# Splitting each weight unit in one piece instead of two on GpSimd

### Which function is being tuned?

```python
def conv_ffn(xn, w_up, conv_w, w_down):
    up = xn @ w_up
    a, g = jnp.split(up, 2, axis=-1)
    a = causal_dwconv(a, conv_w)
    return (jax.nn.silu(a) * g) @ w_down
...
            x = x + short_conv_mixer(xn, a_w_in[l], a_conv[l], a_w_out[l])
...
                kvf = h @ w_kvf
...
            qg = xn @ b_w_qg[j]
...
            x = x + o @ b_w_out[j]
        xn = rmsnorm(x, ffn_norm[l])
        x = x + conv_ffn(xn, ffn_w_up[l], ffn_conv[l], ffn_w_down[l])
...
        proj = h @ w_in[l]
...
        x = x + merged @ w_out[l]
        h2 = _rms_norm(x, norm_ffn_g[l])
        gu = h2 @ w_ffn_in[l]
        ff_gate, ff_up = gu[..., :D_FF_2], gu[..., D_FF_2:]
        x = x + (jax.nn.silu(ff_gate) * ff_up) @ w_ffn_out[l]
```

### Which lines change?

The loop over the two halves is gone: one multiply covers all tiles of a unit and one subtract follows it. The semaphore between the two counts one for each unit instead of two, and the one that frees RAW and lets TensorE start (split_done) is still raised once for each unit, by the subtract.

```diff
-                        for h, (k0_, k1) in enumerate(((0, 4), (4, nk))):
-                            hi = pool.tensor_scalar(WH[s][:, k0_:k1, :], RAW[s][:, k0_:k1, :], 1.0, 1.0, ALU.mult, ALU.mult)
-                            hi.then_inc(high_done, 1)
-                            pool.wait_ge(high_done, p.unit(i, j) * 2 + (h + 1))
-                            lo = pool.tensor_tensor(WL[s][:, k0_:k1, :], RAW[s][:, k0_:k1, :],
-                                                    WH[s][:, k0_:k1, :].bitcast(F32), ALU.subtract)
-                            if h:
-                                lo.then_inc(split_done, 1)
+                        pool.tensor_scalar(WH[s][:, 0:nk, :], RAW[s][:, 0:nk, :], 1.0, 1.0, ALU.mult, ALU.mult).then_inc(high_done, 1)
+                        pool.wait_ge(high_done, p.unit(i, j) + 1)
+                        pool.tensor_tensor(WL[s][:, 0:nk, :], RAW[s][:, 0:nk, :], WH[s][:, 0:nk, :].bitcast(F32),
+                                           ALU.subtract).then_inc(split_done, 1)
```

### Where does the old version spend its time?

How to read it: one execution, slowest core, us unless ns; L and a number is a source line. 1 busy time by engine, 2 the same in 40 slices (tenths; PEclk the granted TensorE clock), 3 DMA queues, 4 the chain that set the end, 5 groups by cost and what they waited for, 6 DMA issues and landing times.

```text
span 2253.0 us, 30102 instructions
## 1 busy us (share of the span) xinstructions
PE 2153.2 (96%) x10839; PEld 1791.8 (80%) x10847; DVE 1003.9 (45%) x1610; ACT 433.0 (19%) x874; POOL 1505.5 (67%) x1615
## 2 busy tenths in 40 slices
PE   6999999999799999999999989998789999999999
PEld 4888888888698878888888768878767888888887
DVE  5565655511456665655531264445663234222201
ACT  2002111100333352211100252213122112111000
POOL 4788888878544447888867654435243878777674
PEclk9999999999999999999999999999899999999999
DMA  3333333223222222333323312213121333333232
GB/s 120 102 103 103 93 102 94 88 84 107 86 76 77 83 86 75 94 101 94 91 78 103 106 48 62 61 47 85 38 56 49 108 96 94 95 101 93 74 99 79
DMA packets 366712, 193.25 MB, mean 86 GB/s; under 512 B 6416, under 2 KB 363120, under 8 KB 366624
## 3 DMA queue, kind: packets, MB, share of 16 engines
q1 hardware_dynamic: 363168, 186.67, 28.6%
q10 hardware_dynamic: 3456, 5.40, 0.8%
HBM read 189.91 MB, written 2.13 MB: 85 GB/s over the span
## 4 chain that ended last, share of the span: by engine, by line
PE 85%; DVE 10%; ACT 3%; issue 1%; POOL 0%; ACTq 0%; DMA 0%; DVEq 0%; POOLq 0%
PE PS L480 21%; PE PS L481 21%; PE PS L482 21%; PE PS L743 2%; PE PS L727 2%; PE PS L744 2%; PE PS L745 2%; PE PS L728 2%; PE PS L729 2%; PE PS L628 1%; PE PS L630 1%; PE PS L629 1%; DVE PROB L1599 1%; PE PS L806 1%; PE PS L940 1%
## 5 line engine op out<-in xcount | busy, mean ns | idle before, releaser
L463 POOL TENSOR_TENSOR RING<-RAW,RING 128x512 fp32r<-128x512 f32 x708 | 969.8, 1370 | 59.0
L460 POOL TENSOR_SCALAR RING<-RAW 128x512 fp32r<-128x512 f32 x708 | 517.6, 731 | 499.5 <-PE PS L745 147.2
L480 PE MATMUL PS<-XH,RING 128*128 128x512 f32 x1352 | 529.9, 392 | 4.4 <-DVE XT L2073 2.6
L481 PE MATMUL PS<-XL,RING 128*128 128x512 f32 x1352 | 527.5, 390 | 0.0
L482 PE MATMUL PS<-XH,RING 128*128 128x512 f32 x1352 | 527.4, 390 | 0.0
L480 PEld LDWEIGHTS PS<-XH,RING 128*128 128x128 f32 x1352 | 254.7, 188 | 60.0 <-DVE XT L2073 3.0
L481 PEld LDWEIGHTS PS<-XL,RING 128*128 128x128 f32 x1352 | 254.6, 188 | 53.6 <-issue 1.2
L482 PEld LDWEIGHTS PS<-XH,RING 128*128 128x128 f32 x1352 | 254.7, 188 | 53.2
L480 PE MATMUL PS<-HH,RING 128*128 128x512 f32 x528 | 205.4, 389 | 0.0
L481 PE MATMUL PS<-HL,RING 128*128 128x512 f32 x528 | 205.4, 389 | 0.0
L482 PE MATMUL PS<-HH,RING 128*128 128x512 f32 x528 | 205.4, 389 | 0.0
(11 more groups left out here) (303 smaller groups left out, 3388.1 us busy)
## 6 DMA issues: line engine op xcount, KB each, us to landing
RAW<-in_ffn_w_up SPq DMA_DIRECT2D x88, 512.0 KB, 3.6
RAW<-in_w_in SPq DMA_DIRECT2D x53, 512.0 KB, 3.5
RAW<-in_w_ffn_in SPq DMA_DIRECT2D x44, 512.0 KB, 3.6
RAW<-in_ffn_w_down SPq DMA_DIRECT2D x32, 512.0 KB, 3.8
RAW<-in_a_w_in SPq DMA_DIRECT2D x24, 512.0 KB, 3.6
RAW<-in_w_kvf SPq DMA_DIRECT2D x17, 512.0 KB, 3.8
RAW<-in_b_w_qg SPq DMA_DIRECT2D x16, 512.0 KB, 3.8
RAW<-in_w_ffn_out SPq DMA_DIRECT2D x16, 512.0 KB, 3.8
```

The lines of the kernel that those rows point to most:

```text
L460: hi = pool.tensor_scalar(WH[s][:, k0_:k1, :], RAW[s][:, k0_:k1, :], 1.0, 1.0, ALU.mult, ALU.mult)
L463: lo = pool.tensor_tensor(WL[s][:, k0_:k1, :], RAW[s][:, k0_:k1, :], WH[s][:, k0_:k1, :].bitcast(F32), ALU.subtract)
L480: pe.matmul(o, WH[s][:, k, :], xh[:, k0 + k, :], start=first and k == 0, stop=False)
L481: pe.matmul(o, WH[s][:, k, :], xl[:, k0 + k, :], start=False, stop=False)
```

### What were the times without the change?

| | |
|---|---|
| median of 3 runs | 2254.87 us (2254.76 to 2257.09) |
| the profiled execution's own time | 2254.76 us |
| its span | 2253.0 us, 30102 instructions |
| TensorE matmul (PE) busy | 2153.2 us, 96% |
| GpSimd (POOL) busy | 1505.5 us, 67% |
| VectorE (DVE) busy | 1003.9 us, 45% |
| ScalarE (ACT) busy | 433.0 us, 19% |
| DMA | 193.25 MB, mean 86 GB/s |
| mean granted TensorE clock | 0.984 of full speed |
| chain that ended last | PE 85%, DVE 10%, ACT 3%, issue 1%, POOL 0% |

### What was expected?

TensorE was taken to bound the kernel where the change acts; gains of 0.6 to 0.8 and 0.3 to 0.8 us at two waits summed to about 1 us of 2255, so 2254 us was predicted, range 2249 to 2258.5.

### Faster or slower?

The kernel now needs 1.1% more time.

The changed kernel took 2280.3 us (median; 2275.85 to 2285.44) beside 2255.6 us (2254.76 to 2257.09), a ratio of 1.0109, 95% interval [1.0081, 1.0138]: slower by about 25 us. The four times lie near 2276 and near 2285 us; what parts these two levels is not known. The trace is of an execution of 2275.8 us, so what it can account for is its own loss of 20.9 us.

A forecast was written before the change was run, and what follows sets the result against it.

The forecast's parts named there:

- what GpSimd saves and what it is worth: GpSimd's split: a unit 0.3 to 0.4 us shorter, gaining about 1 us at TensorE's waits of 7.9 and 3.2 us.
- how the two engines share: GpSimd's subtract and multiply beside VectorE, together 0.74 us lost: fine alternation, so the length of one instruction doesn't matter.
- strongest counter-case: VectorE held for whole GpSimd instructions: its 10% of the chain 3 to 5% longer, about 2264 us; slower had 8%.

### Why was the prediction wrong?

**The main cause.** A GpSimd subtract of 2.4 us, nearly twice as long as the 1.3 before, holds back VectorE instructions that read SBUF beside it, until it ends. In the attention TensorE waits for VectorE's serial run of softmax scaling and normalization, and there the longer hold costs time. With the split in one piece in the attention's 24 units alone the kernel took 2271.3 us, 0.65% over the kernel before; the change took 1.09% more. When the long splits among these that met that run were kept off it by a wait, with nothing made shorter, the ratio fell from 1.0065 to 1.0025, and the attention took 246.7 us, beside 262.4 without the wait and 245.1 in the kernel before. A wait for the scaling alone, with one piece everywhere, was no cure (ratio 1.0125): the subtracts then met the query normalization, and TensorE waited 10.2 us for that instead of 2.3.

**Near: what GpSimd saves and what it is worth.** The prediction said that a unit would be split 0.3 to 0.4 us sooner and that only two waits of TensorE end with a split, worth about 1 us. The unit went from 3.86 to 3.43 us, 0.43 sooner, since one multiply of 1.04 us for two of 0.62 saves 0.2 us where 0.1 had been estimated. The two waits went from 7.9 and 3.2 to 7.0 and 2.8 us, 1.3 us in sum.

**Wrong: how the two engines share.** The prediction took from one stretch, where the subtract had 1.56 us instead of 1.26 and VectorE's instruction 1.55, that both are drawn out in parts, so that they alternate finely and the length of an instruction doesn't matter. This step failed. The same rows also fit one engine waiting for the end of the other's instruction. The subtract ended at 403.14 us and VectorE's instruction 0.54 us later; the multiply behind the subtract ended 0.48 us after that. Alone these two take 0.75 and 0.62 us. The subtract's own 0.30 us too much fit a VectorE instruction that was under way when it began:

```profile
401.50 0.49 DVE L1548 TENSOR_SCALAR W<-W,FC 128x512 f32<-128x512 f32 x1
```

The two readings differ in what a longer instruction does. After the change VectorE's instruction took 2.65 us beside a subtract of 2.44, and again ended 0.55 us behind it. With the multiply divided and the subtract whole the kernel took 2282.0 us and VectorE was busy for 1229 us; with quarters VectorE was busy for 909 us, with halves 1004. VectorE's busy time grows with the length of GpSimd's instructions: mostly with that of the subtract, but with one multiply and two subtracts it was 1088 us too.

The Trainium skill, page "SBUF — State Buffer", section "Who interferes with whom", states that whoever of VectorE and GpSimd issues first has the shared ports for the whole instruction and that the other fully blocks, and that this concerns VectorE instructions with two SBUF inputs or in a two-port mode. The traces agree on the instructions they show: the one with two SBUF inputs went from 1387 to 2496 ns, the one with a PSUM input stayed at 691, and a reciprocal of one element took 0.15 us in the middle of a subtract of 2.40. A scaling with one SBUF tensor and one factor for each partition took 2.26 us instead of 0.35; whether it ran in such a mode the traces don't name.

**Wrong: which way the other side was priced.** The prediction named this hold as its strongest counter-case, at 2264 us, with a chance of 8% for slower. The mechanism was right and the term too small: it spread 3 to 5% over VectorE's share of the chain before. The hold also puts VectorE on the chain where it wasn't. Three waits of TensorE for the softmax weights arose, of 3.8 us each, 11.5 in sum, where there had been none, and the granted clock fell after each: TensorE had sat idle for 3.85 us until 700.56 us, and from 703 to 705 us it was granted 0.50 (1.2 GHz). The stretches of 29 us around the waits had 0.94, 0.94 and 0.88 of full clock, where it was 1.00 before. That is 7.0 us more. In sum TensorE's idle time in the attention grew by 10.5 us and its busy time by 7.0, which are the 17.5 us that the attention lost. A share of the chain before can't price a wait that doesn't exist yet.

**What stays open.** The rest of the loss, 0.45% with halves kept in the attention, goes with growing waits for VectorE in the sliding-window part (5.9 to 9.0 and 12.1 to 13.7 us in the trace), and was not isolated; nor was the 0.25% that stayed when the long splits were kept off VectorE's run. With one multiply and two subtracts the kernel took 2264.1 us; whether the longer multiply or the missing gap between the halves keeps that 0.4% was not tried apart, though the trace has a scaling of 0.88 us instead of 0.29 beside a multiply of 1.08. Nor was it tried to use quarters only where VectorE is waited for.

### What carries over to other kernels?

Where GpSimd and VectorE work side by side on SBUF, the length of one GpSimd instruction is a latency for VectorE, and merging two into one nearly doubles it; look in the trace for VectorE instructions whose duration is bimodal, and at who waits for them. VectorE's busy time alone tells little: 62.9 us more of it between 60 and 600 us cost nothing, as the attention began at 612.4 us in both traces. Before pricing an interference by a share of the chain, look for the places where the held engine has little slack before TensorE needs its result, for there it becomes a new wait.

### What did the hardware show that was not expected?

- A VectorE instruction on 8 elements, 0.17 us undisturbed, took 2.20 us beside a GpSimd subtract of 2.36 us: the held one lost about the same as one with far more to do (an instruction of 512 elements took 2.65 us instead of 0.75).
- GpSimd is held as well. Its 256-element subtract took 1.16 us instead of 0.74 beside VectorE's work, and with quarters everywhere it became the bound of the first mixer and feed-forward, whose end came 16.8 us later (598.9 instead of 582.1 us).
- An idle time of TensorE of 3.85 us was followed by a lower granted clock: 0.59 from 701 to 705 us, 1.00 again from 706 to 710.
